# Router scores taken from the residual in column groups, experts chosen by counts, and five changes of order in a one-core decoder step

### Which function is being tuned?

```python
h = rmsnorm(x, norm1_w) * (1 + sc1) + sh1        # sc, sh, g: six rows of silu(c) @ w_ada + b_ada, per sequence
z, xbc, dt_raw, u, gate_raw = split(h @ w_in)
ya, new_conv, new_ssm = ssd_branch(z, xbc, dt_raw, ...)   # 16 heads, states 16 x 64 x 128 per sequence
yb, new_re, new_im = s5_branch(u, ...)
merged = sigmoid(gate_a) * ya + sigmoid(gate_b) * yb
x = x + g1 * (merged @ w_out)
h = rmsnorm(x, norm2_w) * (1 + sc2) + sh2
x = x + g2 * moe_ffn(h)
# moe_ffn
scores = softmax(t @ w_router)                   # 16 experts in 4 groups of 4
sel = scores + b_router
grp_score = top_k(sel.reshape(-1, 4, 4), 2)[0].sum(-1)
best_grp = argmax(grp_score)
_, idx = top_k(where(in_best_grp, sel, -inf), 2)
wts = scores[idx] / sum(scores[idx])
y = sum over experts of comb[:, e] * ((silu(t @ w1[e]) * (t @ w3[e])) @ w2[e])
```

### What was edited?

It has a large part and five small ones.

**Scores from the residual.** In place of `hT @ w_router`, the scores are computed as ny * (x @ (amul * w_router)) + shift @ w_router. `w_pr` holds the router weights times the prompt's scale, `w_sm` the plain ones, `xs_sm` the sample part of the residual times its scale. PE makes the shift term (`shift_logits`) in the first projection and the main term (`logits(0)`, `logits(1)`) beside the output projection, each with K split over four column groups; `sel9` adds the groups while it turns them. DVE normalizes tiles 0 to 3 and POOL tiles 4 to 7 and the sample part; ACT takes the exponential after four modulations. Softmax is left unscaled (the bias is multiplied by the sum instead). The two experts are those of whom fewer than two in the group rank above, from one comparison of all pairs; the group score is the largest pair sum.

**The small ones:** (1) `ada(3)` stands ahead of `ada_turn(2)`; (2) the first state loads go from ACT to SP, there are 5 buffers (`NH0` = 5), and ACT's S5 stores stand behind the gates; (3) the second of the `sample_states` matmuls reads partitions 32 to 63, for which POOL makes a second copy of `Xs` and splits `Bm`; (4) `project` runs the first half of tile 1 between the halves of tile 0; (5) expert tiles 5 to 7 are loaded ahead of tiles 0 to 4, as soon as `unit_used` is `U_OUTA` and the state stores have landed, and the first token store waits for 4 copies only, which are made in a new order.

```diff
-NH0 = 4
+NH0 = 5
...
             for n in range(N_UNITS):
-                if U_OUTA < n < U_OUTA + 5:
+                if U_OUTA < n <= U_OUTA + KD - NH0:
                     load_states(n - U_OUTA + NH0 - 1)
...
+                if n == U_GLU + NR - 1:
+                    sp.wait_ge(s5_y, 2)
+                    for hp in range(NH0):
+                        load_states(hp)
...
-            for t in range(5):
-                sp.wait_ge(unit_used, max(n for n in range(N_UNITS) if n % NR == MOE_RING[t]) + 1)
-                load_expert(t)
-            sp.wait_ge(unit_used, U_OUT)
+            sp.wait_ge(unit_used, U_OUTA)
             sp.wait_ge(st_hp, 16)
             for b in range(NH0):
                 sp.wait_ge(st_hs[b], 16 * len(range(b, KD, NH0)))
             for t in range(5, 8):
                 load_expert(t)
+            for t in range(5):
+                sp.wait_ge(unit_used, max(n for n in range(N_UNITS) if n % NR == MOE_RING[t]) + 1)
+                load_expert(t)
+            sp.wait_ge(h2t_ok, 4)
+            sp.dma_start(h2_d[0:TP, :].rearrange("(i p) d -> p i d", p=P), h2_tok[:, 0:2, :]).then_inc(h2_st, 16)
             sp.wait_ge(h2t_ok, 6)
-            sp.dma_start(h2_d[0:TP, :].rearrange("(i p) d -> p i d", p=P), h2_tok[:, 0:2, :]).then_inc(h2_st, 16)
...
+            for j in range(4, KD):
+                g.tensor_tensor(hT[:, j, :], xT[:, j, :], ny, ALU.mult).then_inc(cols_ok, 1)
+            pool.wait_ge(xn_ok, KD + 4)
+            pool.wait_ge(cols_ok, XT + 4)
...
+            link(g.tensor_tensor(hs, hs, amul[:, :, 1:NC].unsqueeze(3).to_broadcast(m4), ALU.mult))
+            g.tensor_tensor(hs, hs, mod[:, 24:24 + KD, 1:NC].unsqueeze(3).to_broadcast(m4), ALU.add).then_inc(h_ok, 1)
...
                 for q in range(2):
-                    last = mm(ps[:, 4 + q, :], Xs[0:TS, 2, hp * P:(hp + 1) * P], Bm[0:TS, gr, q * 512:(q + 1) * 512], True, True)
+                    r = slice(q * TS, (q + 1) * TS)
+                    last = mm(ps[:, 4 + q, :], Xs[r, 2, hp * P:(hp + 1) * P], Bm[r, gr, :], True, True)
...
+                    if j != 1:
+                        half(j, 0)
+                    if j == 0:
+                        half(1, 0)
+                    half(j, 1)
...
+                    for r in range(2):
+                        for c in range(4):
+                            last = mm(ps[32 * c:32 * c + 32, 6, LG_B:LG_B + NC], w_sm[:, 4 * r + c, :], mod[:, 24 + 4 * r + c, :], r == 0, r == 1)
...
+            def logits(r):
+
+                pe.wait_ge(amul_ok, 3 + r)
+                for c in range(4):
+                    mm(ps[32 * c:32 * c + 32, 6, LG:LG + TP], w_pr[:, 4 * r + c, :], xT[:, 4 * r + c, 0:TP], r == 0, r == 1)
+                for c in range(4):
+                    last = mm(ps[32 * c:32 * c + 32, 6, LG + TP:LG + T], w_sm[:, 4 * r + c, :], xs_sm[:, 4 * r + c, :], False, r == 1)
...
-            for hp in range(NH0):
-                act.dma_start(h0[hp], h0_src[hp]).then_inc(ld_h0[hp], 16)
...
             glu_gate(0)
+            s5_stores(0, "s5_re_sample", "s5_re_prompt")
             glu_gate(1)
+            s5_stores(1, "s5_im_sample", "s5_im_prompt")
...
+            tt(above, s4.unsqueeze(2).to_broadcast(pairs4), s4.unsqueeze(3).to_broadcast(pairs4), ALU.is_ge)
+            tt(two[:, :, 0:3], s4[:, :, 0:3], s4[:, :, 1:4], ALU.add)
```

More of the change, by code:

```diff
@@ L1009, in project, with half @@
             def project(unit0, bank, src, banks_ps, freed, src_ok, after=None):
+                def half(j, h):
+                    w = unit_tile(unit0 + j // 4, KD)
+                    for k in range(4 * h, 4 * h + 4):
+                        if j == 0:
+                            pe.wait_ge(src_ok, k + 1)
+                        last = mm(ps[:, bank + j % 2, 0:T], w[:, k, (j % 4) * P:(j % 4 + 1) * P], src[:, k, :], k == 0, k == KD - 1)
+                    if h:
+                        last.then_inc(banks_ps, 1)
                 for j in range(KD):
@@ L2015, in _ @@
+            link(tt(sel, score, S[17], ALU.add))
             s4 = r_[:, 1, :].rearrange("p (c e) -> p c e", e=EPG)
-            e4 = [s4[:, :, k] for k in range(4)]
+            two = part(z_r, 18 * 3 * NE, 3 * NG, 6)
+            above = part(z_r, 21 * 3 * NE, 3 * NG, EPG, EPG)
+            ranks = [r_[:, k, :].rearrange("p (c e) -> p c e", e=EPG) for k in (25, 26)]
             q = [r_[:, 6 + k, 0:3 * NG] for k in range(8)]
-            link(tt(q[0], e4[0], e4[1], ALU.max))
-            link(tt(q[1], e4[0], e4[1], ALU.min))
```

266 lines of the change are left out of this document (158 added, 108 removed).

### Where does the old version spend its time?

The page is one execution under the profiler, slowest core; times in us unless marked ns, Lnnn a source line. Parts: engine busy times, 40 slices in busy tenths (PEclk is TensorE's granted clock), DMA queues, the critical chain, the costliest instruction groups (busy, mean ns, idle before and its releaser), DMA issues. The chain is left out here.

```text
span 701.8 us, 8947 instructions
## 1 busy us (share of the span) xinstructions
PE 639.4 (91%) x3357; PEld 394.5 (56%) x3357; DVE 361.8 (52%) x957; ACT 149.9 (21%) x301; POOL 131.0 (19%) x225
## 2 busy tenths in 40 slices
PE   4889999999999899999889998659999999998894
PEld 2367777767766687566557775523444344344242
DVE  3886785888879344678662214522124134123036
ACT  4432444110000331222310013311011011011103
POOL 3200120698886022003000000010000000000000
PEclk9899998999999999999999999569999999999998
DMA  8989533122333710999574336969999999999921
GB/s 276 387 210 390 185 120 130 60 101 81 120 122 120 222 27 0 342 348 350 190 229 160 121 120 237 421 240 417 424 424 430 427 421 431 426 421 430 427 121 71
DMA packets 64383, 178.58 MB, mean 254 GB/s; under 512 B 9828, under 2 KB 27956, under 8 KB 58192
## 3 DMA queue, kind: packets, MB, share of 16 engines
q1 hardware_dynamic: 56628, 168.48, 62.5%
q10 hardware_dynamic: 6412, 4.77, 2.3%
q0 software_dynamic: 1296, 4.72, 1.8%
HBM read 170.56 MB, written 7.39 MB: 254 GB/s over the span
## 5 line engine op out<-in xcount | busy, mean ns | idle before, releaser
L628 PE MATMUL psum<-projection_region,ring 128*128 128x288 f32 x768 | 196.8, 415 | 5.9 <-DVE projection_region L1529 4.3
L628 PEld LDWEIGHTS psum<-projection_region,ring 128*128 128x128 f32 x768 | 146.6, 194 | 52.7 <-issue 10.0
L628 PE MATMUL psum<-ring,gate_region 128*64 128x512 f32 x400 | 108.4, 608 | 3.5 <-DMA mixer_region<-in_w 2.7
L1529 DVE TENSOR_TENSOR gate_region<-gate_region,psum 128x288 f32<-128x288 f32 (+1 forms) x16 | 12.0, 750 | 174.0 <-PE psum L628 148.7
L1213 ACT ACTIVATE gate_region<-psum 128x512 f32<-128x512 f32 (+2 forms) x65 | 35.8, 564 | 283.5 <-PE psum L628 172.6
L628 PE MATMUL psum<-mixer_region,gate_region 128*64 128x512 f32 x256 | 79.4, 600 | 0.0
L628 PEld LDWEIGHTS psum<-ring,gate_region 128*64 128x64 f32 x400 | 34.4, 140 | 71.9 <-issue 70.6
L612 POOL TENSOR_TENSOR gate_region<-group_key 128x1 f32<-128x1 f32 x8 | 1.7, 207 | 254.6 <-DVE gate_region L2080 145.0
L1535 DVE SCALAR_TENSOR_TENSOR x_features<-psum,modulation,x_features 128x256 f32<-128x256 f32 x72 | 34.1, 474 | 29.1 <-PE psum L628 29.1
L628 PEld LDWEIGHTS psum<-mixer_region,gate_region 128*64 128x64 f32 x256 | 24.6, 139 | 22.1 <-issue 21.7
L628 PE MATMUL psum<-gate_region 128*128 128x288 f32 x128 | 34.8, 414 | 0.0
(11 more groups left out here) (253 smaller groups left out, 819.6 us busy)
## 6 DMA issues: line engine op xcount, KB each, us to landing
ring<-in_w SPq DMA_DIRECT2D x25, 2048.0 KB, 22.4
mixer_region<-in_w SPq DMA_DIRECT2D x15, 2048.0 KB, 26.8
ring<-in_w_ada SPq DMA_DIRECT2D x12, 2048.0 KB, 9.8
ring<-in_w_in SPq DMA_DIRECT2D x10, 2048.0 KB, 11.6
projection_region<-in_w SPq DMA_DIRECT2D x4, 2048.0 KB, 23.5
tok_region<-in_w SPq DMA_DIRECT2D x4, 1536.0 KB, 25.4
ring<-in_w_glu SPq DMA_DIRECT2D x2, 2048.0 KB, 7.6
ring<-in_w_out_a SPq DMA_DIRECT2D x2, 2048.0 KB, 10.3
```

The lines of the kernel that those rows point to most:

```text
L628: return nc.tensor.matmul(out, lhsT, rhs, start=first, stop=last, skip_group_check=True)
L1529: return v.tensor_tensor(out, x, y, op)
```

### How fast was the old version?

| | us |
|---|---|
| median of 3 runs | 703.69 (700.77 to 705.63) |
| the profiled execution, its own time | 703.6 |
| its span in the trace | 701.8 |

### What happened to the run time?

The kernel now needs 2.7% less time.

| | before | after |
|---|---|---|
| time, median (lowest to highest) | 702.29 us (700.77 to 705.63, 4 runs) | 683.89 us (682.94 to 687.25, 4 runs) |
| ratio after / before | | 0.9725, 95% interval 0.9682 to 0.9768 |
| span of the profiled execution | 701.8 us | 681.7 us |
| mean granted clock of that execution | 0.951 | 0.957 |
| gather landed (issue + duration) | 458.96 + 4.50 = 463.46 | 440.14 + 4.53 = 444.67 |

The account below looks back on a forecast made before the run. Bound: a chain through the first gather's landing, then a DMA-full expert block of 238.3 us. Gains 0.3 + 2.1 + 6.5 + 0.6 + 10.4 = 19.9 took 703.6 to 683.7 us, range 676 to 692.

Parts of the forecast that it names:

- The base: From the first gather's landing to the end: 238.3 us that move as a whole; PE's own speed matters little.
- the block: From the first gather's landing to the end: 238.3 us before, again 238 us expected, no gain of its own.
- Start: PE's first tile, which waits 1.64 us for DVE: gain 0.3 us, between 0 and 1.0.
- GLU: First GLU gate: table loaded early, PE's 2.71 us stall shrinks; gain 2.1 us, between 1.4 and 2.7.
- Quads: Quads on PE: row groups 3.8, state wait 1.32, clock 1.35; gain 6.5 us, between 0 and 9.
- the state loads come late, because the quads get shorter: Rival in the quads, shared with row groups not overlapping: about 4 us of new waits, 687.5; joint chance 0.10.
- Projections: First projection: half tile gains 1.9, new PE work costs 1.3; net 0.6 us, between -0.5 and 1.5.
- Router: From `ny` ready to gather landed: 21.1 us for 31.6, gain 10.5 less 0.1, so 10.4; bounds 4.2 and 13.
- the store keeps its 10 us: Rival at the token store: gather lands at 27.4 after `ny`, 6.3 us less gain, 690.0; chance 0.12.
- more of the router is hidden: Rival in the router: list and store each 2.5 us earlier, 681; with other upper bounds 677; chance 0.13.
- POOL was no rival: Rival in the router: POOL's products cost 3 us instead of 1.53, everything behind moves 8.5; 692; chance 0.05.
- The rival of the slow clock: Rival in the quads and neighbours: some 50 us of PE work at 1.2 GHz, 33 us more, 717; chance 0.04.

Follow-up runs that it names:

- the filler: Changed kernel with 38 transposes of the identity, whose result nobody reads, in PE's two idle gaps of the router: 681.03 us (679.78 to 686.03).

### Why was the prediction right?

**The base held.** "It moves as a whole": the block took 236.6 to 238.3 us in thirteen kernels whose gathers landed from 442.1 to 463.5. "PE's own speed in it matters little" holds up to some 6.5 us of more work.

**Start** was 0.1 instead of 0.3: PE's wait for DVE grew from 1.64 to 2.01. Nothing rests on this term, since in runs with the same code there the first tile started anywhere from 38.3 to 44.4 us. **GLU** was 2.1 as worked out, by the mechanism named; the runs with a fast first unit show that the same edit is worth 6.1 when PE arrives at full clock. That before and after both had the slow one was chance.

**Quads** gave 7.0 for 6.5. The row groups brought 1.2 in the first and in the second quad, 0.6 in the third beside POOL, and nothing in the fourth, as forecast (14.4 us from the end of its cumulative sums to `ada(10)`, in both): 3.1 for 3.8. The wait of 1.32 and the clock behind it (1.33) went. The other 1.2 came from the first quad, where before had a stretch of lower clock and after had none. That was not in the sum: "no earlier quad had the idle and none the slow clock" was misread, for the granted clock of before was 0.91 from 280 to 300 us, and its first quad took 18.30 us where the second took 17.10. What the prediction missed is that wait and row groups hang together: it priced the fifth buffer at 2.67, and without it 8.4 would have been lost. Nor is the wait of 1.32 a fixed number: before with the new tile order alone, whose quads are the same, had none there and one of 2.66 in the fourth quad. Its rival ("the state loads come late, because the quads get shorter") is real with four buffers; the fifth is what kept it away.

**Projections** were 0.7 for 0.5, with 1.8 to 1.9 gained and 1.05 to 1.2 of new work for the 1.3 forecast. The stall that goes is 2.00 only with PE at full clock ahead of it; with the slow squares the gain is 0.9.

**Router** was the term that was mis-sized: 8.9 for 10.5. Two steps failed. "Four normalizations ... slowed by POOL to about 0.5, to 3.0": they took 0.69 each, behind score operations that POOL had slowed as well, and ended at 4.4. ACT's modulations therefore ended at 7.2 instead of 6.0, PE's turns of the prompt rows at 9.0 instead of 7.8, and the counts opened at 12.26 instead of 11.2, the list at 17.3 instead of 16.2. The slow clock is not in this miss, because the prediction had priced PE's turns by the earlier trace rows, where they ran mostly at half clock. The other 0.5 is the hand-over of the list to POOL's gather, 0.9 for 0.4. The store was sized too carefully: 4.0 and 1.9 us for 5.3 and 4. So list and store were not even: the store was done 1.8 us ahead of the list. The rival "the store keeps its 10 us" is the one that the tile order decides. Its price was too low: it is 14.1 us, and it would have taken the whole router term and not 6.3. The rival "more of the router is hidden" is what the filler shows: with PE's transposes at full clock the gather lands 2.5 us earlier, as priced. The choice was not ready at 8.6, though, but at 10.1, which PE's slower turns hid. POOL was no rival: its products took 0.90 us each for the 1.53 allowed, and its part was done 5.8 us after `ny` for the 9.2 forecast.

**The block** gave 1.3 that nobody had forecast, by the granted clock behind its last weight load. It made up for most of the router's miss. That the sum fits within 0.2 us is partly such luck. Taken term by term the errors are 0.2, 0.5, 0.2, 1.6 and 1.3 us, and their sizes, not the 0.2, tell how good the working was.

**The rival of the slow clock** for the quads did not come about in the profiled execution (clock 1.00 from 280 to 320 us), but it is real in a small size. The run with more expert transposes has the same quads, and its first two took 17.16 us each instead of 15.81 and 15.85. Its window there (us, PE's busy time with its count, granted clock, DMA share, GB/s):

```profile
280.00:300.00 20.00, 19.54 (x180) 0.91 1.03 374
```

That is 2.7 us, about as much as the row groups give in these two quads. The clock also bit in the router stage, where PE got idle time: 2.5 us. There before has its lowest clock as well: the slices with 0.5 and 0.6 are those from 439 to 474 us, not 456 to 491.

### What carries over to other kernels?

Where an edit takes away a wait, look for what waits next at the same place, and price the two together: here the row groups need the fifth buffer and the new router needs the tile order. Alone the row groups were worth 0.6 us, the tile order 0 to 1.4 and the new router nothing; the pairs brought 5.8 (7.0 less the clock of the first quad) and 8.9. Give a small store that a later step needs an empty queue ahead of it, by moving the large loads to where nobody waits. Where PE idles ahead of serial work, move useful work into the gap: here the work itself was 1.6 us off the path. And look at PE's clock behind such a gap before pricing what follows: in the same code it made 2.3 us between two executions.

### What did the runs show of the hardware?

- The store of 1 MB took 4.0 to 4.2 us in the eleven kernels with at most one 2 MB load issued in the 12 us ahead of it, and 8.8 and 14.1 us with three 2 MB loads issued 17 and 11 us ahead of it on the same queue. The 128 KB behind it took 1.9 to 4.1, and 10.3 and 13.3.
- A stall of PE against a fixed moment of another engine grows when PE is faster, and its clock falls behind it: 2.71 us of idle time with the unit ahead partly at half clock (5.84 us), 4.27 us with it at full clock (4.15), and then 6.61 us for a unit that takes 4.15.
- The same two idle times of 2.70 and 2.3 to 2.6 us in the router stage left the granted clock at 0.50 to the end of the stage in the changed kernel, and for only some 6 us with four buffers, in the same code. That alone was 2.3 us.
- A DVE operation of 128 x 32 took 0.18 us alone and 0.77 beside a POOL product, more than four times as long; for 128 x 288 it was 0.38 and 0.69 to 0.84.
